# GpSimd takes over the long convolution's running sums for chunks one to six, with a ring of thirteen slabs

## The edit

Running sums of chunks one to six move from VectorE to GpSimd, for both halves; chunk seven's stay on VectorE. GpSimd does them right after it issues the slab that replaces the chunk's last tap slab, so in between it waits for the convolution's result and for ScalarE's square, and the slabs behind wait with it. ScalarE's square of a chunk waits for GpSimd's sum of the chunk before. The ring has thirteen slabs; for the room, the small tile cc32 is laid over gsb. The turns of TensorE, ScalarE and VectorE and of the PSUM banks are other ones (those strings are left out).

```diff
-NRING = 12
+NRING = 13
 BANKS = (0, 1, 2, 3, 4, 5)
...
@@ -346,10 +345,10 @@
         y_carry = sb("y_carry", [128, 8, 4, 8], BF16)
         h_carry = sb("h_carry", [128, 8], F32)
         lc32 = sb("lc32", [128, 8, 3], F32)
-        cc32 = sb("cc32", [128, 8, 30], F32)
         Zs = [sb("Zs%d" % i, [128, NREQ, 11], BF16) for i in range(2)]
         Ys = sb("Ys", [128, 4, NREQ, 10], BF16)
         gsb = [sb("gsb%d" % i, [128, 4, NREQ, 8], BF16) for i in range(2)]
+        cc32 = gsb[0][:].rearrange("p g r t -> p (g r t)").bitcast(F32)[:, 0:240].rearrange("p (c t) -> p c t", c=8)
         zs32 = sb("zs32", [128, 8, NREQ, 3], F32)
         h0 = sb("h0", [128, 8, NREQ], F32)
         glus32 = [sb("glus%d" % i, [128, NREQ, 8], F32) for i in range(2)]
@@ -368,6 +367,7 @@
         pe_norm, pe_ffn, pe_mix, pe_att, pe_mem = [sem("pe_" + s) for s in ("norm", "ffn", "mix", "att", "mem")]
         act_norm, act_ffn, act_mix, act_att, act_mem, act_const = [sem("act_" + s) for s in ("norm", "ffn", "mix", "att", "mem", "const")]
         dve_norm, dve_ffn, dve_mix, dve_att, dve_mem, dve_const = [sem("dve_" + s) for s in ("norm", "ffn", "mix", "att", "mem", "const")]
+        pool_mix = sem("pool_mix")
         slab_in = [sem("slab_in%d" % i, 16) for i in range(NRING)]
         in_vecs, in_phased, in_zs, in_h0, in_wlru, in_sel, in_back, in_mem = [
             sem("in_" + s, 16) for s in ("vecs", "phased", "zs", "h0", "wlru", "sel", "back", "mem")]
@@ -887,7 +887,7 @@
                 yield
                 act.wait_ge(*dve_mix("cv", si, sid, c))
                 if c >= 2:
-                    act.wait_ge(*dve_mix("qsum", si, sid, c - 1))
+                    act.wait_ge(*pool_mix("qsum", si, sid, c - 1))
                 act.activation(out=(g.sd if c else g.qsum)[:, :n], in_=g.c[c][:, :n], func=AF.Square).then_inc(*act_mix.up("csq", si, sid, c))
 
             def mixer(si, g):
@@ -1196,17 +1196,14 @@
             def conv_sums(si, g, c):
                 sid = g.sid
                 n = n_in(sid, si, "mx")
-                if c:
+                if c == 7:
                     yield
                     dve.wait_ge(*dve_mix("cv", si, sid, c))
-                    if c > 1:
-                        dve.wait_ge(*dve_mix("csum", si, sid, c - 1))
-                    dve.tensor_tensor(out=g.csum[:, :n], in0=g.c[c][:, :n], in1=(g.csum if c > 1 else g.c[0])[:, :n], op=ALU.add).then_inc(
-                        *dve_mix.up("csum", si, sid, c))
+                    dve.wait_ge(*pool_mix("csum", si, sid, c - 1))
+                    dve.tensor_tensor(out=g.csum[:, :n], in0=g.c[c][:, :n], in1=g.csum[:, :n], op=ALU.add).then_inc(*dve_mix.up("csum", si, sid, c))
                     yield
                     dve.wait_ge(*act_mix("csq", si, sid, c))
-                    if c >= 2:
-                        dve.wait_ge(*dve_mix("qsum", si, sid, c - 1))
+                    dve.wait_ge(*pool_mix("qsum", si, sid, c - 1))
                     dve.tensor_tensor(out=g.qsum[:, :n], in0=g.qsum[:, :n], in1=g.sd[:, :n], op=ALU.add).then_inc(*dve_mix.up("qsum", si, sid, c))
 
             def mixer(si, g):
@@ -1354,6 +1351,19 @@
                     return wv_d[i[0]][:, 2048 * i[1]:2048 * i[1] + 2048]
                 return {"out": wout_d, "wq": wq_d, "wo": wo_d, "wk": wk_d, "ks": kTs_d, "vs": vs_d}[kind][i[0]]
 
+            def conv_sums(si, g, c):
+                sid = g.sid
+                n = n_in(sid, si, "mx")
+                pool.wait_ge(*dve_mix("cv", si, sid, c))
+                if c > 1:
+                    pool.wait_ge(*pool_mix("csum", si, sid, c - 1))
+                pool.tensor_tensor(out=g.csum[:, :n], in0=g.c[c][:, :n], in1=(g.csum if c > 1 else g.c[0])[:, :n], op=ALU.add).then_inc(
+                    *pool_mix.up("csum", si, sid, c))
+                pool.wait_ge(*act_mix("csq", si, sid, c))
+                if c > 1:
+                    pool.wait_ge(*pool_mix("qsum", si, sid, c - 1))
+                pool.tensor_tensor(out=g.qsum[:, :n], in0=g.qsum[:, :n], in1=g.sd[:, :n], op=ALU.add).then_inc(*pool_mix.up("qsum", si, sid, c))
+
             gs = {"n": 0}
 
             def sample_state():
@@ -1379,6 +1389,11 @@
                 pool.dma_start(out=ring[n % NRING][:, :src.shape[1]], in_=src).then_inc(slab_in[n % NRING].sem, 16)
                 if key[0] == S_IN and key[2] == "tp" and key[4] == 0:
                     sample_state()
+                if n >= NRING:
+                    behind = slabs.order[n - NRING]
+                    if behind[2] == "tp" and behind[4] == 2 and 1 <= behind[3] <= 6:
+                        conv_sums(behind[0], HA, behind[3])
+                        conv_sums(behind[0], HB, behind[3])
 
 
         def sync_program(sp):
@@ -1414,7 +1429,7 @@
                     if parts == 4 and sid == "b":
                         sp.wait_ge(*dve_att("o", si, sid, 3, 1))
                         for dst, src in ((o_lc_p, lc32[:].rearrange("p c t -> p (c t)")), (o_lh_p, h_carry[:, :]),
-                                         (o_cc_p, cc32[:].rearrange("p c t -> p (c t)")), (o_lc_s, zs32[:].rearrange("p c r t -> p (c r t)")),
+                                         (o_cc_p, cc32.rearrange("p c t -> p (c t)")), (o_lc_s, zs32[:].rearrange("p c r t -> p (c r t)")),
                                          (o_lh_s, h0[:].rearrange("p c r -> p (c r)"))):
                             sp.dma_start(out=dst, in_=src).then_inc(out_end.sem, 16)
                         yield
```

More of the change, by code:

```diff
@@ new lines @@
+    "012345012345012345012345012345012345012345012345012345012345012345012345012345012350124350124350124350243150243150243510243510245310452314"
+    "520314523014235012345024350124530124304135024052314523014523052314052314521304512014230152403120534205103452345104510451023451453153154310"
+    "254310254310254310251042304521430521430521430521452314025134052314520314250314250314250312540321540321540321540321540321540321540321540321"
+    "540321540321540321540321540321540321540321540321540321540321453021453015243015423015423015423015423015423015423015423015423015423015423015"
@@ new lines @@
+    "423015423015423015423015423015420153420153420152301243501435023104254203140253145234250314214205312041304513054230541532041043205132405204"
+    "503241503245024053140523140253410310101012501250125012501432501432501432501432143543052140325140325140325140325140531431205423105423105423"
+    "105423105423104523014532014532014532014532014532014532014532014532014532014532145032451032451023451023451023541023541023541032541032541032"
+    "541032541032541032541032541032541032541032541032540312503142503142503142501403124501245023451023521340512304512304120541205413204135201430"
@@ L40 @@
+    "124301524315430143201450132541302513042513042130034502341505050505023503520350230524130524130524130524132041503412350412350412350412350412"
+    "350124315240531240531240531240532140532140532104532104532104532104532104532104532104532104532104532104352014352014325013254")
 EARLY = 2
@@ L57 @@
     "tensor": turns(
[L58 to L61, removed]
@@ L62 @@
-        "a3ba5b4ab19ab2a4b2a3b7a2ba9ba3ba4b2ab4aba4b10a2b6a2b2a8b6a8babab4ab4a2b2a5b8a3ba3b4ab7aba7b3a3ba6baba5b6a6babab6a2b2a5ba2b2ab7ab3ab11a2ba3"
-        "b3ab2aba2ba7b2ab4a2b2a3ba3bab4aba7b3a4ba4baba6b4ab2a5b10ab2abab6a4b3abab7a11b4a3b5a4baba3b2a2b5ababa3b5a2b2a2b5ab2a23b3ab2ab6ab6a3b5a5b4a3"
-        "ba3b3ab4a20bab2a2ba6bab6aba2b6ab10a2b3a2b5a5ba6baba3bababab3a5bab7a2b3a3b10a9b4aba3b2ab2ab2ab4a2b6a9b2a3b2ab2ab13"),
-    "scalar": turns(
[L66 to L73, removed]
@@ L74 @@
-    "vector": turns(
[L75 to L83, removed]
@@ new lines @@
+        "a8b4a8b4a3b2a3b12ab2ab9maba7b2a3mam2bm2ba2m2b3mb4mb4mb2aba10ba3ba8b6a6mamabab5a8b2a3ba9b2a6b6a5b12a2b7ab3a5b6ab5a2bab2ab2a2ba2babab2a9b4ab"
+        "5a5b3a2ba2b7aba20b3a2b2a4b2ab4ab9a7bab5a3ba2b3a2b4a19ba2b10sb7sbsb5sab2ab2sb2s2basba5sb2s2abs2bsa5ba3b4a4b3a11ba7b10sasb2ab7sa2sa4sb6a5bab"
+        "5a2b3ab7s2a3sbsababa4b3aba6ba3ba2s2b4ab6s2a3sa2sabsasb2sb6ab5a3b2a2ba6b4a4b6a3b3a3b4a4b4a7baba10b9aba8b3aba7b2ab5ab5a7b3a6ba3ba2bab3a2b2a2"
+        "ba7b10a2b9aba2b5a2b3a2b2a4b2a4bab7a3babababab5a3b2a5b3ab3abab2aba2ba2b2a4b2a2ba19b2ab3ab2a2bab5ab2a2bab6a3ba6ba2b7a16b2aba8b2ab14ab3ab3a3b"
@@ new lines @@
+        "ababab7a2ba12ba3ba5b7a4b8ab3ab3a2babab2a3ba7babab12a5b3ab2ab2ab3a2ba4ba2b4ab3a2b5a6b3a3ba4bab2a10b4aba6b2ab7a2b7a2b4a5b23a3ba2b3a2ba2ba7ba"
+        "9bab6a8b3a3ba13b8a7b16a2b15a14ba2b6abab9a6b2a2ba6b4a4b8a3ba3b3a15b2aba2babababab2ab7ab3a7b4a28b8a6ba2b2ab6a4b3ab10ab6abab7a6ba6ba7b3ab2ab2"
+        "a5b8ab2ab2abab2a3ba3b3a4b2ab6ab4abababababab3a2b2a2baba3bab6a3bab10"),
+    "scalar": turns(
+        "a8iab2ab2ab2ab2a2b2a2bab6ab4m6bm2bma4ba2m3bm2am2b2mb4m2ba7ba4b3a3m2a3ba2ba6ba2bab2abab3ae2b2c2babc3eb2eacabc2b2c3f2bd2abd3f2e2dbdbc2adcd2c"
+        "fdc2fd2b2d4ef2eabd2bc2acd2cd2c2e2f2abc2ac4e2dadbd4f2cacbc4bdade2c2df2dcd2fbd2e2fdc3d3c7d6a3da12b3ab2a2b4ab2a2b2aba4b2a5b5a2b2ababab2ab2ab2"
```

(15 more changed lines are left out.)

## The program it belongs to

```python
def token_mixer(h, conv4_buf, lru_h0, conv31_buf, p):
    z = h @ p['w_in']
    z_x, z_g, z_v, z_gate = jnp.split(z, [D_LRU, 2 * D_LRU, 2 * D_LRU + D_CONV], axis=-1)
    xc, new_conv4 = causal_dwconv(z_x, conv4_buf, p['lru_conv_w'], p['lru_conv_b'])
    lru, new_h = rg_lru(xc, lru_h0, p['lru_w_a'], p['lru_b_a'], p['lru_w_x'], p['lru_b_x'], p['lru_lambda'])
    y_lru = jax.nn.gelu(z_g) * lru
    glu = z_v * jax.nn.sigmoid(z_gate)
    c, new_conv31 = causal_dwconv(glu, conv31_buf, p['conf_conv_w'], p['conf_conv_b'])
    y_conf = jax.nn.silu(layernorm(c, p['conf_ln_g'], p['conf_ln_b']))
    out = jnp.concatenate([y_lru, y_conf], axis=-1) @ p['w_out']
    return out, new_conv4, new_h, new_conv31
```

## Where the time went without the edit

| | |
|---|---|
| median of three runs | 1893.2 us (1889.99 to 2190.1) |
| profiled execution | 1894.77 us |
| its span, slowest core | 1893.2 us |
| TensorE busy | 1757.6 us (93%) |
| VectorE busy | 919.3 us (49%) |
| ScalarE busy | 944.4 us (50%) |
| GpSimd busy | 220.6 us (12%) |
| granted TensorE clock, slowest core | 0.968 |

### One profiled run, no edit

The page is one execution under the profiler, slowest core; times in us unless marked ns, Lnnn a source line. Parts: engine busy times, 40 slices in busy tenths (PEclk is TensorE's granted clock), DMA queues, the critical chain, the costliest instruction groups (busy, mean ns, idle before and its releaser), DMA issues.

```text
span 1893.2 us, 41234 instructions; the slowest of 8 cores (1877.8 to 1893.2 us)
## 1 busy us (share of the span) xinstructions
PE 1757.6 (93%) x14480; PEld 1127.0 (60%) x14480; DVE 919.3 (49%) x2133; ACT 944.4 (50%) x1799; POOL 220.6 (12%) x421
## 2 busy tenths in 40 slices
PE   6999999689899989999968999999999996999997
PEld 3665567455567757676736556666665673556664
DVE  3221678865622152157766641152218687755214
ACT  4322667866533342267976741252137776774122
POOL 1111121100102111011100000010101110000100
PEclk9999999899899989999989999999999998999998
DMA  9997889816989999668965635594844985433651
GB/s 188 164 158 123 137 140 168 137 28 113 187 137 160 174 182 174 108 112 128 173 115 90 148 63 91 101 189 78 146 68 84 158 149 92 90 67 58 118 91 67
DMA packets 69767, 234.56 MB, mean 124 GB/s; under 512 B 8352, under 2 KB 13088, under 8 KB 68768
## 3 DMA queue, kind: packets, MB, share of 16 engines
q0 software_dynamic: 60048, 208.23, 66.4%
q1 hardware_dynamic: 9520, 23.68, 4.1%
HBM read 428.16 MB, written 13.38 MB: 233 GB/s over the span
## 4 chain that ended last, share of the span: by engine, by line
PE 80%; DVE 7%; ACT 5%; issue 4%; DMA 4%; DVEq 0%; ACTq 0%; SPq 0%; POOL 0%; POOLq 0%
PE ps L437 50%; PE ps L490 16%; PE ps L584 4%; PE ps L551 3%; DMA ring<-wgu 2%; PE ps L458 1%; DMA ring<-vs 1%; PE ps L446 1%; PE ps L538 1%; ACT L193 1%; DVE yg_a L1051 1%; DMA TX_a<-x_in 1%; DVE yg_a L1025 1%; DVE yg_b L1025 1%; PE ps L527 1%
## 5 line engine op out<-in xcount | busy, mean ns | idle before, releaser
L437 PE MATMUL ps<-yg_a,ring 128*128 128x384 bf16 x2976 | 512.1, 327 | 7.4 <-DMA ring<-wgu 6.3
L437 PE MATMUL ps<-yg_b,ring 128*128 128x384 bf16 (+1 forms) x2976 | 455.2, 309 | 0.2 <-DVE Y_a L1128 0.2
L437 PEld LDWEIGHTS ps<-yg_a,ring 128*128 128x128 bf16 x2976 | 289.8, 98 | 198.9 <-issue 13.3
L437 PEld LDWEIGHTS ps<-yg_b,ring 128*128 128x128 bf16 x2976 | 290.8, 98 | 143.7 <-issue 1.3
L1065 DVE TENSOR_TENSOR big_b<-Cp_b,ps 128x384 bf16<-128x384 f32 (+1 forms) x132 | 67.2, 509 | 247.0 <-PE ps L437 241.3
L816 ACT ACTIVATE Cp_b<-ps 128x384 f32<-128x384 f32 (+1 forms) x132 | 60.0, 454 | 240.0 <-PE ps L437 233.8
L1065 DVE TENSOR_TENSOR big_a<-Cp_a,ps 128x384 bf16<-128x384 f32 x132 | 72.4, 553 | 216.6 <-PE ps L437 211.7
L490 PE MATMUL ps<-big_a,ring 128*128 128x384 bf16 x1056 | 176.9, 326 | 0.0
L193 ACT ACT_TABLE_LOAD x133 | 170.6, 1283 | 3.4 <-PEq L243 1.1
L816 ACT ACTIVATE Cp_a<-ps 128x384 f32<-128x384 f32 x132 | 64.2, 490 | 203.8 <-PE ps L437 197.8
L490 PE MATMUL ps<-big_b,ring 128*128 128x384 bf16 (+1 forms) x1056 | 158.5, 308 | 0.0
(11 more groups left out here) (275 smaller groups left out, 2332.9 us busy)
## 6 DMA issues: line engine op xcount, KB each, us to landing
ring<-wgu POOLq DMA_DIRECT2D x132, 512.0 KB, 10.4
ring<-wd POOLq DMA_DIRECT2D x66, 512.0 KB, 7.1
ring<-win POOLq DMA_DIRECT2D x48, 512.0 KB, 10.7
ring<-taps POOLq DMA_DIRECT2D x48, 512.0 KB, 11.9
ring<-wout POOLq DMA_DIRECT2D x24, 512.0 KB, 12.0
ring<-kTs POOLq DMA_DIRECT2D x16, 512.0 KB, 15.7
ring<-vs POOLq DMA_DIRECT2D x16, 512.0 KB, 14.5
ring<-taps POOLq DMA_DIRECT2D x24, 256.0 KB, 11.4
```

Source lines behind the costliest of these rows:

```text
L437: ins = pe.matmul(out, l, m, start=(k == 0), stop=(k == n - 1))
```

## Timing with the edit

The edit cost 1.3% of the run time.

The changed kernel takes 1918.41 us (median of five runs, 1917.82 to 1968.1; the kernel before, beside it, took 1894.86, from 1889.99 to 2190.1). The ratio is 1.0131, with a 95% interval of 1.0118 to 1.0144. The profiled execution has spans of 1908.9 to 1916.3 us on its eight cores.

What follows compares the result with a forecast made beforehand. In the mixer TensorE was taken as the limit while its matmuls run, VectorE with ScalarE behind them. The terms gave 1893 - 18 (gain) + 5 (costs) = 1880 us, range 1862 to 1900.

Steps and rivals of the forecast that it cites:

- the sum: Whole kernel: 1893 - 18 + 5 = 1880 us, gain in the mixers against GpSimd's own adds and slower VectorE operations.
- perhaps 1 us a pass: In the mixer, VectorE operations running beside GpSimd's adds get slower, costing perhaps 1 us a pass.
- 18 us: Total gain in the mixers from taking 72 adds off VectorE, at 6 us a pass.
- six adds in the tail: End of a pass: adds of chunk five (both halves) and six (A) precede half A's wait; 3.3 us a pass.
- the smaller backlog: Adds moved earlier let VectorE come into the tail less far behind, 2 us more a pass.
- half B: Half B's tail in each pass gains perhaps 1 us.
- stand ahead of the wait: At a pass's end, six VectorE adds of 0.55 us precede the wait for half A's last sums; 3.3 us.
- The rival that I named: Slab queue held for half B's square: two late slabs a pass, 5 us each, give 1910 us; no separate chance.
- A GpSimd add takes twice VectorE's duration: Assumed for GpSimd's adds; the last one before chunk seven then costs 0.6 us a pass.
- most of what leaves VectorE lies under busy matmuls: In the mixers, most of about 38 us of adds taken off VectorE is hidden and worth nothing.

## Afterwards

### Why the prediction was wrong

I forecast 1880 us and got 1918.41; the time lay outside the range of 1862 to 1900 and on the other side of the kernel before.

**The main cause, which the sum priced at 3 us: GpSimd's adds hold up VectorE.** The sum had "perhaps 1 us a pass" for slower VectorE operations beside them. With the turns, the ring and all waits as in the changed kernel, but GpSimd's adds cut to 8 columns, the kernel took 0.9986 of the time before (1886.94 us) and VectorE was busy 890.9 us; with full-width adds it took 1.0131 (1918.41 us) and 934.3 us. That is some 27 us, nine times the 3 us of the sum. So 72 adds cost VectorE 43.4 us, 0.60 us each, more than the 28.4 us (919.3 less 890.9) that their move took off it. The net, 15.0 us more work on VectorE, is what the two pages show. The other way round, the kernel before with 72 adds on tiles of GpSimd's own, with no wait for another engine, went from 1890.17 to 1910.68 us. The loss falls in the three mixers, which took 578.7 us together, 547.5 with the narrow adds. Of these 31.2 us, 7.8 are TensorE's wait for half A's last sums (50.4 us in three, 42.6 with the narrow adds); the others are spread over many short waits, and TensorE's own busy time rose by 8.2 us. In the tail of the third pass a scan that takes 1.02 us alone took 4.16 us.

The Trainium skill says in SBUF — State Buffer, section "Who interferes with whom", that VectorE and GpSimd share a pair of SBUF ports under an exclusive lock, for which a VectorE instruction with two SBUF inputs contends against a GpSimd instruction that reads SBUF. The traces agree: the scan with two SBUF inputs went from 1016 to 1401 ns, while the operation with one input in PSUM stayed at 850 and 846. By that page the one that loses waits for the other's whole instruction. A copy of 32 elements that took 0.96 us instead of 0.17, beside adds of 1.10 us, fits that length of wait; it has one SBUF input, and whether it ran in one of the two-port modes, in which that section has copies contend too, no run here shows.

**The gain was sized about four times too large.** I took 18 us: 3.3 us a pass for six adds in the tail, 2 us for the smaller backlog, 1 us for half B. With the adds gone from every engine and no wait put in their place the kernel took 1885.85 us, a ratio of 0.9974, about 5 us, and even these lay outside the mixers. In the old turns the same relief shortened the mixers by 3.4 us (541.7 to 538.3, medians over cores). The step that failed is "stand ahead of the wait" as a price: before, in the 17.4 us in which TensorE waited in the first pass, VectorE was busy 14.59 us and ScalarE 14.23, and an add taken away leaves the rest of the chain between the two. Leaving the adds out of the kernel before, in its own turns, shortened the wait for half A's last sums only from 36.8 to 33.3 us. That ScalarE's chain is what held the rest is argued from these busy times, not shown by a run of its own.

**The new turns and the ring had no term.** In the kernel without any of these sums the wait for half A's last sums was 42.9 us in the new turns, 33.3 in the old ones, and the mixers took 543.3 and 538.3 us. Outside the mixers the changed kernel is 8.4 us shorter than the one before (1335.3 against 1343.7, medians of eight cores). Both are small beside the loss, and whether the turns or the thirteenth slab give the second is open.

**The rival that I named is not the cause.** I took a slab queue held for ScalarE's square as the strongest way to a loss, at 1910 us. The queue was held: GpSimd sat idle 196.0 us ahead of its additions to qsum. But TensorE's waits for slabs didn't grow (13.4 us before, 6.4 after), and from the kernel with narrow adds and the held queue to the one with neither the time fell by 1.1 us only (1886.94 to 1885.85). Thirteen slabs were enough; whether twelve would have been wasn't tried. The 1910 us came near the measured time by luck, not for the reason given.

**What was right.** A GpSimd add takes twice VectorE's duration: 1104 ns on idle tiles, against 552. The Trainium skill, in GPSIMD Engine Reference, section "Engine selection", has about twice for two-input elementwise operations, and this trace agrees. And most of what leaves VectorE lies under busy matmuls and is worth nothing: some 30 us of VectorE gave about 5 us of time.

### What to carry to other kernels

Moving an elementwise operation from VectorE to GpSimd is not a move of its duration: here each add of up to 384 f32 columns with two SBUF inputs took 0.4 us off VectorE and put 0.5 to 0.6 us back, as the operations beside it grew longer. Before such a move, list what VectorE runs at that time; if it reads two tensors from SBUF or makes short SBUF copies, price each GpSimd add at about half its own duration on VectorE, as measured here (0.52 us for 1.10), until a run of your own says otherwise. And price the freed engine by the wait that it ends: run the kernel once with the work left out, which here bounded the whole gain at 5 us.
